# Eight-core transformer layer: modulation in four blocks, unit 0's v projection ahead of the main slots, 48 slots in place of 64

## The diff under test

The pieces of `w_ada` are applied in another order, so that shift and scale of 512 of the 2048 columns at a time are complete after 8, 16, 24 and 32 pieces, and each block of unit 0 is turned when its own are there. x has 16 places in place of eight, in the weight ring and v areas, and its first two tiles of unit 1 are loaded when the last of the 32 pieces is used. The positions are no longer stored with x: two small tables are stored, and GpSimd adds them again to unit 0's x ahead of the residual (eight more additions of 128x2048 beside the output projection). Unit 0's 16 v tiles move out of the slots to stand ahead of and between unit 1's turns; the slots are then 48, the scan begins in slot 3 (1.75 steps a slot to slot 15, then 1.5), and a piece of `w_ada` goes with every slot. The ring's pieces for the first slots wait for the last turn, since x lies there. The copy of each scan's last state (`fs`) moves from VectorE to ScalarE. The tables of the scan stay on VectorE and ScalarE, eight of them on ScalarE ahead of the last block's HT.

```diff
+    XS += [words((A_RING if i % 4 < 2 else A_V + 4096) + (i % 2) * 2048, 2048) for i in range(8)]
...
-    LAG = 8
-    SLOTS = 64
+    LAG = 3
+    SLOTS = 48
+    UZ = 16
+
+    def steps_until(t):
+
+        return 0 if t <= LAG else (t - LAG) * 7 // 4 if t <= UZ else min(64, 22 + (t - UZ) * 3 // 2)
...
-    UB_AT = [n if n < 8 else 8 + (n - 8) * 3 // 2 if n < 24 else 32 + (n - 24) * 2 for n in range(32)]
+    UB_AT = [0, 0, 0, 0, 1, 2, 3, 4, 5, 6, 7, 8, 9, 10, 12, 13, 14, 15, 17, 18, 20, 21, 23, 24, 25, 27, 28, 29, 31, 32, 33, 34]
...
+    TURNS = [(q, 4 * j + k) for j in range(4) for q in range(2) for k in range(4)] + [(q, k) for q in (2, 3) for k in range(16)]
+    TURN = {qk: n for n, qk in enumerate(TURNS)}
+
+    def turn_bank(q, k):
+
+        n = TURN[q, k]
+        return PS[(7, 4, 5)[n % 3] if n < 32 else (7, 5, 6)[(n - 30) % 3]]
+
+    MODB = (3, 0, 3, 0)
+
+    def ROWB(n, h):
+        return PS[((5, 6), (4, 7))[n % 2][h]]
+
...
-            if c < 4:
-                keep_x(2 * c, 2 * c + 2)
             tables(c)
-        e.wait_ge(xp.sem, xp[7])
-        e.wait_ge(pe_.sem, pe_["T", 0])
-        for i in range(8, 12):
-            xload(e, i)
+        e.wait_ge(pe_.sem, pe_["mod", ADA0[31]])
+        xload(e, 8)
+        xload(e, 9)
+        e.wait_ge(pe_.sem, pe_["T", 1])
+        xload(e, 10)
+        xload(e, 11)
         for c in range(8, 16):
             tables(c)
-        e.wait_ge(pe_.sem, pe_["T", 1])
-        for i in range(12, 16):
-            xload(e, i)
         for gt in range(8):
+            if gt == 4:
+                e.wait_ge(pe_.sem, pe_["T", 2])
+                for i in range(12, 16):
...
-        xl = C("ld_xs7", 16)
-        e.wait_ge(xl.sem, xl[15])
         for i in range(32, len(psrc)):
             if psrc[i][4] < 0:
                 piece(e, i)
-        e.wait_ge(pe_.sem, pe_["T", 2])
-        C("ld_wv0", 16).inc(e.dma_start(out=flat(WV[0]), in_=w_in_v[0], max_dma_last_dim=PACKET), "wv")
         pool_pieces(e, 0, LAG)
...
+        def block(j):
+            turn(0, 4 * j, 4 * j + 4)
+            turn(1, 4 * j, 4 * j + 4)
+
+        mods(0, 5)
         rows(0)
-        mods(6, 7)
-        for gt in range(8):
+        rows(1)
+        mods(5, 7)
+        flip_b(0)
+        rows(2)
+        rows(3)
+        mods(7, 9)
+        rows(4)
+        rows(5)
+        mods(9, 10)
+        flip_b(1)
+        rows(6)
+        mods(10, 11)
+        rows(7)
+        mods(11, 13)
+        flip_b(2)
+        mods(13, 15)
+        block(0)
+        mods(15, 17)
+        flip_b(3)
+        mods(17, 18)
+        block(1)
+        mods(18, 20)
+        for gt in (4, 5, 6):
             flip_b(gt)
-            mods(7 + 3 * gt, 8 + 3 * gt)
-            if gt < 7:
-                rows(gt + 1)
-            mods(8 + 3 * gt, 10 + 3 * gt)
...
+        flipped_b(0)
+        for i in range(4):
+            squares(e, i)
+        flipped_b(1)
+        for i in range(4, 8):
+            squares(e, i)
         start_root(e, 0)
+        flipped_b(2)
         start_root(e, 1)
-        for c in range(4):
+        block(0)
+        flipped_b(3)
+        block(1)
+        for gt in (4, 5, 6):
+            flipped_b(gt)
+        block(2)
+        flipped_b(7)
+        for c in range(8):
             table(c)
-        e.wait_ge(dv.sem, dv["scm"])
...
+        def scales(j):
+            ks, kc = slice(4 * j, 4 * j + 4), slice(16 + 4 * j, 20 + 4 * j)
+            pm = PS[MODB[j]][:, 0:64].rearrange("p (k v) -> p k v", v=2)
+            e.wait_ge(pe_.sem, pe_["mod", 19 + 4 * j])
+            done.inc(e.tensor_copy(out=MODT[:, ks, :], in_=pm[:, ks, :]))
+            step(e.tensor_copy(out=MODT[:, kc, :], in_=pm[:, kc, :]))
+            step(e.scalar_tensor_tensor(out=SCM[:, ks, :], in0=MODT[:, kc, :], scalar=1.0,
+                                        in1=GPM[:, ks].unsqueeze(2).to_broadcast([128, 4, 2]), op0=ALU.add, op1=ALU.mult), ("scm", j))
...
+        stacks_b(0)
+        for gt in range(4):
+            positions(gt)
+        stacks_b(1)
+        for gt in range(4, 8):
+            positions(gt)
+        start_ms(e, 0)
+        stacks_b(2)
+        start_ms(e, 1)
+        start_diag(e, 0, step)
+        scales(0)
+        start_diag(e, 1, step)
+        stacks_b(3)
+        scales(1)
+        for gt in (4, 5, 6):
+            stacks_b(gt)
+        scales(2)
+        stacks_b(7)
+        for c in range(10):
             table(c)
-        e.wait_ge(pe_.sem, pe_["mod", 31])
-        step(e.tensor_copy(out=MODT[:, 0:32, :], in_=PS[0][:, 0:64].rearrange("p (k v) -> p k v", v=2)))
-        step(e.scalar_tensor_tensor(out=SCM, in0=MODT[:, 16:32, :], scalar=1.0, in1=GPM.unsqueeze(2).to_broadcast([128, 16, 2]),
-                                    op0=ALU.add, op1=ALU.mult), "scm")
-        for c in range(4, 16):
+        scales(3)
+        for c in range(10, 16):
             table(c)
...
+        for s in range(8):
+            v(s)
+            if s in (5, 7):
+                strips(0 if s == 5 else 1)
+        turn(2, 0, 8)
+        strips(2)
+        turn(2, 8, 16)
+        for s in range(8, 16):
+            v(s)
+            if s in (9, 11, 13, 15):
+                strips(3 + (s - 9) // 2)
+        turn(3, 0, 8)
+        strips(7)
+        turn(3, 8, 16)
+        ht = C("s_act")
         e.wait_ge(ht.sem, ht["ht", 3, 15])
-        e.wait_ge(bt.sem, bt["bt", 7, 1])
...
+        def last(s):
+
+            e.wait_ge(dv.sem, dv["scan", s])
+            fin = SST[s % 2].rearrange("p (r u t c) -> p r u t c", r=2, u=2, t=4)[:, :, 1, :, 32]
+            done.inc(e.activation(out=FSR.rearrange("p (g r t) -> p g r t", g=64, r=2)[:, s, :, :], in_=fin, func=AF.Copy), ("fs", s))
...
-            fin = SST[s % 2].rearrange("p (r u t c) -> p r u t c", r=2, u=2, t=4)[:, :, 1, :, 32]
-            done.inc(e.tensor_copy(out=FSR.rearrange("p (g r t) -> p g r t", g=64, r=2)[:, s, :, :], in_=fin), ("fs", s))
...
-            ld.inc(e.dma_start(out=XT[i % 2][:, :], in_=xrows(xpos_d if u == 0 else x_in[1], t)), ("res", i))
+            ld.inc(e.dma_start(out=XT[i % 2][:, :], in_=xrows(x_in[u], t)), ("res", i))
             if i == 0:
                 e.wait_ge(ga.sem, ga["mt", 1, 7])
+                C("ld_posc", 16).inc(e.dma_start(out=POSB[:, 1024:2048], in_=posc_d), "all")
+            if u == 0:
+                if i:
+                    e.wait_ge(po.sem, po["pos", i - 1])
+                C("ld_posr", 16).inc(e.dma_start(out=POSB[:, 0:1024], in_=posr_d[16 * t:16 * t + 16, :].unsqueeze(0)
+                                                 .to_broadcast([8, 16, 1024])), i)
+            if i == 0:
                 for n in range(2):
                     C("ld_gm%d" % n, 16).inc(e.dma_start(out=GM[n], in_=rows_d[0, n].partition_broadcast(128)), "all")
...
+            if i < 8:
+                pc, pr = C("ld_posc", 16), C("ld_posr", 16)
+                e.wait_ge(pc.sem, pc["all"])
+                e.wait_ge(pr.sem, pr[i])
+                done.inc(e.tensor_tensor(out=XT[i % 2][:, :], in0=XT[i % 2][:, :], in1=POSB, op=ALU.add), ("pos", i))
+                e.wait_ge(done.sem, done.n)
```

More of the change, by code:

```diff
@@ L259, in build @@
     PIDX = {p[0]: i for i, p in enumerate(psrc)}
-    fills = []
+    fills = [("v", s) for s in range(16)]
     for t in range(SLOTS):
[L264 to L269, removed]
+        fills += [("ub", gt, i) for gt, i in ub_of(t)]
+        if t < UZ:
+            fills.append(("v", 16 + t))
+        else:
+            fills += [("U", t - UZ), ("Z", t - UZ)]
     FILL = {name: i for i, name in enumerate(fills)}
@@ L320, in build @@
     BSB = [carve(A_G1, 1024).bitcast(BF16).rearrange("p (g d r m) -> p g d r m", g=4, d=2, r=2) for _ in range(2)]
+    BTS = [carve(A_G1, 1024).bitcast(BF16) for _ in range(2)]
     TBF = [words(A_G1 + i * 516, 516) for i in range(2)]
@@ L325, in build @@
     LAM = carve(A_HT, 192)
-    POSC = carve(A_HT, 1024)
-    ROWT = carve(A_HT, 1024)[0:16, :]
+    G64 = [carve(A_HT, 64) for _ in range(20)]
     FREQ = carve(A_HT, 512)
@@ L330, in build @@
     PTB = carve(A_HT, 512)
+    taken[A_HT] = 4096
+    POSC = carve(A_HT, 1024)
+    ROWT = carve(A_HT, 1024)[0:16, :]
     RSEL = carve(A_HT, 1024)[0:16, :]
-    BTS = [carve(A_HT, 1024).bitcast(BF16) for _ in range(2)]
-    G64 = [carve(A_HT, 64) for _ in range(20)]
     A_GEN = A_WORK
@@ L376, in sp_start @@
         dv, ac, pe_ = C("s_dve"), C("s_act"), C("s_pe")
+        e.wait_ge(ac.sem, ac["row"])
+        ps = C("st_pos", 16)
+        ps.inc(e.dma_start(out=posc_d, in_=POSC))
+        ps.inc(e.dma_start(out=posr_d.rearrange("(r m) x -> r m x", m=8), in_=ROWT.unsqueeze(1).to_broadcast([16, 8, 1024])), "all")
         for gt in range(8):
@@ L442, in piece @@
             kind, n = psrc[old][0]
-            if kind == "ada" and n < 32:
+            if kind == "ada" and n < 32 and i < 32:
                 used, key = C("s_pe"), ("mod", n)
+            elif kind == "ada" and n < 32:
```

(145 more changed lines are left out.)

226 lines of the change are left out of this document (112 added, 114 removed).

## What the kernel has to compute

```python
mod = silu(c) @ w_ada + b_ada                      # shift_m, scale_m, gate_m, shift_f, scale_f, gate_f
x = x_sample + grid_pos_embed(...)                 # unit 0 only; rows: 2048 values
h = rmsnorm(x, g_pre_mix) * (1 + scale_m) + shift_m
u_a, v_a, u_b = split(h @ w_in, [1024, 2048], axis=-1)
y_a = u_a * (einsum("hpq,bnqhd->bnphd", w_s, rmsnorm(v_a, g_v)) + b_s)   # 8 heads, chunks of 128
y_b = s5_mixer(u_b, ...)                           # 64 groups, scans in both directions, GLU
mix = concat([rmsnorm(y_a), rmsnorm(y_b)]) @ w_out
x = x + gate_m * rmsnorm(mix, g_post_mix)
h = rmsnorm(x, g_pre_ffn) * (1 + scale_f) + shift_f
x = x + gate_f * rmsnorm(square(relu(h @ w_ff1)) @ w_ff2, g_post_ffn)
# outputs: x of both units, final scan states of the prompts
```

## The kernel as it stood

| | us |
|---|---|
| time, median of 3 runs (2952.4 to 3178.88) | 2954.43 |
| the profiled execution's own time | 2945.56 |
| its span on the slowest core, number 2 | 2944.0 |
| TensorE matmul busy in it | 2690.0 (91%) |
| VectorE busy | 1721.3 (58%) |
| ScalarE busy | 775.1 (26%) |
| GpSimd busy | 458.3 (16%) |

### One profiled run, no edit

One profiled execution on the slowest core, in us unless ns is written; L12 is line 12 of the kernel. 1 busy time (PEld: TensorE's weight loads), 2 busy tenths in 40 slices (PEclk: granted clock), 3 DMA queues, 4 the chain that ended last, 5 costly groups with the idle time before them and its releaser, 6 DMA issues.

```text
span 2944.0 us, 44047 instructions; the slowest of 8 cores (2921.4 to 2944.0 us)
## 1 busy us (share of the span) xinstructions
PE 2690.0 (91%) x14892; PEld 1303.8 (44%) x14892; DVE 1721.3 (58%) x2704; ACT 775.1 (26%) x1483; POOL 458.3 (16%) x405
## 2 busy tenths in 40 slices
PE   1555999998678999999999999999999999999997
PEld 1355444444334554444444444444344444444443
DVE  6856478999486775154455455446545545545546
ACT  1367234555354554300100100103310010010013
POOL 1110033233342222000000000001400000000004
PEclk9997999999799999999999999999999999999999
DMA  9998879897637335455655644455974554554555
GB/s 223 172 281 217 172 159 198 182 181 158 175 67 189 141 142 143 72 90 97 101 86 91 109 73 87 79 101 107 254 132 72 82 77 72 81 78 72 80 78 172
DMA packets 185687, 378.47 MB, mean 129 GB/s; under 512 B 20656, under 2 KB 60400, under 8 KB 173568
## 3 DMA queue, kind: packets, MB, share of 16 engines
q0 software_dynamic: 105200, 207.63, 44.7%
q1 hardware_dynamic: 80272, 168.02, 17.9%
HBM read 508.18 MB, written 75.04 MB: 198 GB/s over the span
## 4 chain that ended last, share of the span: by engine, by line
PE 79%; DMA 10%; DVE 5%; issue 3%; ACT 1%; POOL 1%; SPq 0%; DVEq 0%; ACTq 0%; POOLq 0%
PE PS L1839 29%; PE PS L1864 28%; PE PS L1768 7%; DMA SB<-w_ada 5%; PE PS L1058 3%; PE PS L1069 3%; PE PS L1077 2%; PE PS L1883 2%; DMA rec<-SB 2%; DVE SB L863 1%; DMA SB<-ymix 1%; PE PS L1785 1%; PE PS L1125 1%; DMA SB<-w_out 1%; PE PS L469 1%
## 5 line engine op out<-in xcount | busy, mean ns | idle before, releaser
L1839 PE MATMUL PS<-SB 128*128 128x512 bf16 x4096 | 889.5, 379 | 0.0
L1864 PE MATMUL PS<-SB 128*128 128x512 bf16 x3840 | 837.2, 380 | 8.7 <-ACT SB L1962 6.9
L2098 DVE TENSOR_TENSOR SB<-PS,SB 128x512 f32<-128x512 f32 x928 | 636.0, 691 | 153.6 <-DVE SB L2098 111.5
L2084 DVE TENSOR_TENSOR SB<-SB 128x512 bf16<-128x512 f32 x256 | 181.1, 708 | 755.3 <-ACT SB L1998 755.3
L1839 PEld LDWEIGHTS PS<-SB 128*128 128x128 bf16 x4096 | 400.5, 98 | 480.9 <-issue 0.3
L1864 PEld LDWEIGHTS PS<-SB 128*128 128x128 bf16 x3840 | 375.8, 98 | 465.1 <-issue 14.4
L1998 ACT ACTIVATE SB<-PS 128x512 f32<-128x512 f32 x256 | 152.9, 598 | 1221.1 <-PE PS L1839 1221.1
L1628 POOL DMA_DIRECT2D SB<-w_ff x128 | 95.1, 743 | 1465.2 <-PE PS L1864 733.4
L1768 PE MATMUL PS<-SB 128*128 128x512 bf16 x1024 | 225.2, 381 | 8.9 <-DMA SB<-w_out 8.9
L1768 PEld LDWEIGHTS PS<-SB 128*128 128x128 bf16 x1024 | 100.3, 98 | 128.7 <-issue 12.6
L469 PE MATMUL PS<-SB 128*128 128x2 bf16 x1280 | 44.3, 164 | 82.0 <-DMA SB<-w_ada 81.8
(11 more groups left out here) (201 smaller groups left out, 2296.0 us busy)
## 6 DMA issues: line engine op xcount, KB each, us to landing
SB<-w_ff POOLq DMA_DIRECT2D x128, 1024.0 KB, 9.5
SB<-w_ada POOLq DMA_DIRECT2D x80, 512.0 KB, 11.3
SB<-xp SPq DMA_DIRECT2D x16, 1024.0 KB, 6.5
ys<-SB SPq DMA_DIRECT2D x16, 1024.0 KB, 5.5
yp<-SB SPq DMA_DIRECT2D x15, 1024.0 KB, 4.1
SB<-rec SPq DMA_DIRECT2D x32, 386.0 KB, 6.2
rec<-SB SPq DMA_DIRECT2D x16, 516.0 KB, 16.4
SB<-xs SPq DMA_DIRECT2D x8, 1024.0 KB, 43.0
```

The lines of the kernel that those rows point to most:

```text
L1839: mm = e.matmul(PS[(G * 8 + i) % 4][:, :], lhsT=wv[:, k, (cc % 2) * 128:(cc % 2 + 1) * 128], rhs=HTU[u][k][:, th * 512:(th + 1) * 512], st ...
L1864: mm = e.matmul(PS[4 + n % 4][:, :], lhsT=AT[G % 2][:, cc, t * 128:(t + 1) * 128], rhs=wv[:, cc, (nb % 2) * 512:(nb % 2 + 1) * 512], start ...
L2084: done.inc(e.tensor_tensor(out=AT[G % 2][:, cc, th * 512:(th + 1) * 512], in0=R, in1=R, op=ALU.mult), ("sq", G, i))
L2098: done.inc(e.tensor_tensor(out=fsl, in0=PS[bank][:, :], in1=fsl, op=ALU.add), ("f", G, n))
```

## Forecast, written ahead of the run

Bounds in turn: DMA to 167 us, a chain of turns, tables and x loads to 290, then TensorE and later VectorE. First slot at 315 plus 421 us of slots ends at 736, 20 us earlier: 2934 us, 2902 to 2962 (8 in 10).

## Measured

Change in run time: +2.0%.

| | before | after |
|---|---|---|
| time, median (us) | 2953.41 (4 runs, 2950.55 to 3178.88) | 3010.57 (4 runs, 3009.45 to 3411.01) |
| span of the slowest core in the profile | 2944.0 (core 2) | 3008.8 (core 5) |
| ratio of the times, with its 95% interval | | 1.0202 [1.0188, 1.0216] |

The prediction was 2934 us, 2902 to 2962: the wrong side and outside the range. That the kernel became slower is clear of the noise; whether by over 2% isn't, since the interval holds 2%.

What follows compares the result with a forecast made beforehand.

Steps and rivals of the forecast that it cites:

- the places of x: Prelude, 167 to 290 us: loads of x counted in the chain of turns, tables and root factors; no term for them in the sum.
- TensorE's idle time in the prelude takes the v tiles in: Ahead of the slots: unit 0's 16 v tiles, about 56 us of TensorE, go into its idle time.
- the first slot comes at 315 us: End of the prelude: it doesn't keep its 290 us, and the first slot was put at 315 us.
- the last block waits for its scale to about 185 us: Prelude, unit 0's turns: the last block still waits for ten tables on VectorE, to about 185 us.
- Blocks hide unit 0's turns, about 35 us: Prelude: turning unit 0 by blocks hides about 35 us of turns.
- way to the other side: VectorE and loads of x delay unit 1's turns: first slot at 345 us, slots 430 us, 2974 us; no chance of its own.
- The slots shrink from 466 to 421 us: The slots: estimated at 421 us in four groups, where they took 466 us; they end at 736 us, 20 us earlier.
- the four terms, 35, 118, 250 and 18 us: The slots: three slots of 35 us, thirteen of 118 (TensorE-bound), twenty-eight of about 250 (VectorE-bound), four of 18 us.
- The step that VectorE bounds the last 28 slots: Later slots: twenty-eight slots of about 250 us are bound by VectorE, busy 194 of 211 us before.
- VectorE's loss of the copy of the last states, 30.2 us: The slots: VectorE loses the copy of the last states, 30.2 us of its work.
- GpSimd's additional 4.5 us a tile fits beside the output projection: Behind the slots: GpSimd's additional 4.5 us a tile fits there, so the stages behind should not move.
- A time over 2% slower: Whole kernel: slower by over 2% got 0.03, within 2% 0.85, faster by over 2% 0.12.

## Review

### Why the prediction was wrong

The main cause: 16 v tiles, 56 us of TensorE, and with the earlier start of the scan four of eight strips were moved from the slots into the prelude, which grew by 66 us (first slot at 350.6 us in the median of the cores, 284.4 before), while the slots, paced by VectorE in their later part, became only 21 us shorter. With v tiles, strips and slots put back as before, and the rest of the change kept, the kernel took 2985.1 us in place of 3010.6 us: 25 of the 57 us. The late addition of the positions costs 20 us (2990.6 us without it), and with both taken back the kernel took 2967.0 us; the rest, about 15 us, is in the prelude, most of it from a later load of unit 1's last x tiles.

The 66 us of the prelude come apart like this. 28 us are the half of the v tiles that nothing hides: with the tiles behind all turns the first slot came at 378.6 us. About 21 us lie between that kernel's prelude less its v tiles, 323 us, and the 301.7 us of the kernel with v tiles, strips and slots put back; that these are the four strips and VectorE's matrices for them is the likeliest reading and was not tried alone. The last 17 us lie between 301.7 and 284.4 us, as told under the places of x below.

- **TensorE's idle time in the prelude takes the v tiles in; the first slot comes at 315 us.** Half right, and the largest error: it came at 355.3 us on the profiled core and 350.6 us in the median, 35 to 40 us later. The prediction named what lengthens the prelude (ten tables ahead of the last block, evictions behind ScalarE's tables, squares and diagonals behind v tiles), and gave one of them a number: the last block waits for its scale to about 185 us. It waited to 200.9 us, 16 us longer, since the tables wait for the stores of older ones. The other 24 us came after that: TensorE waits 17.5 us for the first eviction, 9.8 us for unit 1's first diagonals, and 15.2 us for a strip whose matrices VectorE could build only after it had waited 13.6 us for squares that ScalarE did between evictions. The programs of three engines, each in order, made v tiles, squares and matrices take turns. With the squares two tiles earlier that wait fell by 6.8 us and the time by 8 us. The strips that moved with the v tiles had no term.
- **Blocks hide unit 0's turns, about 35 us.** Right in kind, worth less. Behind the last piece of `w_ada` TensorE still turns for 12.8 us where it turned for 35.6, so 23 us are hidden. But unit 0 is turned at 208 us in the profile after (215 us before, by TensorE's timeline), because the last block waits for the tables. The last piece is also used later, at 174 us in place of 167; why, no run shows.
- **The places of x.** The prediction counted the loads of x among the chain of the kernel before and named a delay by them only in its way to the other side; its sum had no term for it. The change counts 16 places of x, and there are ten different ones. Unit 1's last four tiles wait for the turn of its first four. With v tiles, strips and slots as before, ScalarE waited 8.4 to 10.8 us for these tiles on every core, which it did on none in the kernel before; this is 11 of the 17 us by which the first slot of that kernel still came later. The other 6 us stand already at unit 1's first diagonals, behind the later last piece. In the changed kernel the tiles are loaded at 300.8 us, where the kernel before loads them at 234; ScalarE reaches their squares at 308.9 us and doesn't wait for the load.
- **The slots shrink from 466 to 421 us.** The direction was right and the size wrong: 469.3 to 448.7 us in the median. On the profiled core the four terms, 35, 118, 250 and 18 us, measured 32, 127, 263 and 26 us, and 6 us more passed until the next stage's first matmul. The step that VectorE bounds the last 28 slots was right in the main (with 26 us of its work left out they got 15 us shorter), though the row that it was read from has TensorE as busy as VectorE, 195 and 194 of 211 us. VectorE's loss of the copy of the last states, 30.2 us, wasn't 30.2 us saved. The scan's groups of instructions, with the gating product, summed to 383.5 us before and to 366.8 us after: 16.7 us less. The two additions next to the copy grew by 17.7 us (26.6 and 26.6 us to 37.1 and 33.8 us): GpSimd's work stretches what VectorE runs beside it, which was the copy before and is its neighbours now. With 64 slots and this copy gone from VectorE, the slots took 472.9 us, no less than the 469.3 us before.
- **GpSimd's additional 4.5 us a tile fits beside the output projection.** Wrong: the stage up to the MLP grew by 17.2 us, and it was 375.5 us again, as before (375.1 us), without the addition of the positions and its loads. By busy time it does fit: GpSimd's two additions are 9.0 us a tile, and a tile comes every 15.6 us. But the residual addition lies on a chain from VectorE over GpSimd to VectorE, ScalarE and the transposes, at whose start TensorE has no slack: VectorE waited 8.4 us for gate rows that are queued behind the position tables, and TensorE waited 8.2 us at the first tile. The next seven tiles took 5 us more, in which VectorE's small step takes 1.39 us in place of 0.22 us while GpSimd adds, and the wait at the last tile grew by 2.7 us. What loads and additions cost each by itself wasn't tried.
- **The named way to the other side** (first slot at 345 us, slots of 430 us, 2974 us) was the one that happened, and it was sized too mildly: the slots took 449 us, and the stage behind them was not in it. A time over 2% slower was given 3 chances in 100; it came out at 1.0202, on that edge.

What stays open: whether the 21 us are the four strips and their matrices alone, what the lower granted clock adds in the slots' last half (0.90 against 0.97), and why the last piece of `w_ada` is used 7 us later.

### What to carry to other kernels

Idle time of an engine is no free room for work unless the wait is on something that the work doesn't touch: trace each wait to its releaser, and ask whether the moved work's evictions, buffers and bank releases go through that same engine's program order. Count also what has to move along with it, here the strips that an earlier scan needs, and the buffers that two groups of tiles share, since they set when a load may start. Where two engines are balanced, taking 56 us from one shortens the stage only down to the other; count the other's work in that stage first, and count it as what it takes beside its neighbours. An addition on a second engine is hidden only if the chain that it sits in has slack, which a comparison of busy sums doesn't show.

### What the runs showed of the hardware

Some of VectorE's operations wait for a GpSimd operation that has begun, to its end. Timeline of the changed kernel, core 5, VectorE and GpSimd:

```profile
644.42 0.41 DVE L1414 TENSOR_TENSOR SB<-SB 128x256 f32<-128x256 f32 x1
...
650.48 1.49 DVE L1414 TENSOR_TENSOR SB<-SB 128x256 f32<-128x256 f32 x1
...
660.52 1.20 DVE L1409 COPY SB<-SB 128x2 f32<-128x2 f32 x1
...
974.99 2.48 DVE L2158 BATCH_NORM_STATS2 SB<-SB 128x6 f32<-128x512 f32 x4
```

```profile
650.32 1.37 POOL L1114 TENSOR_TENSOR SB<-SB 128x512 f32<-128x512 f32 x1 [0.41 <-ACT SB L1297]
...
660.44 1.25 POOL L1114 TENSOR_TENSOR SB<-SB 128x512 f32<-128x512 f32 x1 [5.98 <-ACT SB L1297]
```

The same addition takes 0.41 us alone and 1.49 us when GpSimd's starts just before it; a copy of two elements, 0.16 us alone in the trace, takes 1.20 us. Not every operation that reads SBUF is hit: the four statistics of 128x512 take 2.48 us beside a GpSimd addition of 4.50 us, as long as with GpSimd idle (2.47 us). The Trainium skill, page "SBUF — State Buffer", section "SBUF: two separate sides", says that the two engines share a pair of SBUF ports under a lock that one operation holds for its whole length, and that on VectorE's side it concerns operations with two inputs in SBUF and those in a mode that uses both ports. The trace agrees for the additions, which have two inputs, and for the statistics, which have one: the added time, 1.08 us for the addition and 1.04 us for the copy, is what was left of GpSimd's operation, to 0.2 us.

Taking a small instruction away from VectorE doesn't take the stretch with it. Duration in ns of each of the 64 (shortest, median, longest) of the copy that was moved and of the addition behind it, in the kernel before, and of that addition in the changed kernel:

```profile
L1280 DVE COPY SB<-SB x64: 156/167/1254, 374.0 to 743.9; 128x8 f32<-128x8 f32 x64
L1300 DVE TENSOR_TENSOR SB<-SB x64: 410/413/426, 366.3 to 740.4; 128x256 f32<-128x256 f32 x64
...
L1413 DVE TENSOR_TENSOR SB<-SB x64: 410/418/1715, 396.6 to 787.6; 128x256 f32<-128x256 f32 x64
```

Before, the copy is stretched in some of the steps and the addition in none; with the copy gone, the addition is stretched.
